# Two early weight loads, earlier blanks, and two vector steps moved, in an encoder layer on eight cores

## The chip, the cores and the metric

One Trainium2 chip; one launch runs the same program on all 8 NeuronCores, each with its own inputs. The cores do not talk to each other. The metric is the device time in microseconds (us) of the slowest core. Before the change three runs took 594.77, 597.07 and 597.89 us (median 597.07).

## The reference, cut to what matters

One transformer-like layer over a prompt of 2048 rows and a sample of 64 rows with a cache of 512 earlier rows. All arrays are float32.

```
h = rms(x, g_pre_mix)
q | k | v | f | B | C | u = split(h @ w_in)
logf = log_sigmoid(f + b_f);  c = cumsum(logf)
attn = softmax(q k^T / 8 + c_q - c_k, causal) @ v          (8 heads of 64)
conv = B * causal_conv3(C * u)                             (512 channels)
x = x + rms(concat(rms(attn, g_attn), rms(conv, g_conv)) @ w_o, g_post_mix)
x = x + rms(relu(rms(x, g_pre_mlp) @ w_up)^2 @ w_down, g_post_mlp)
```

New keys, values, log forget values and the last two convolution rows are outputs too.

## The kernel before, in words

Every core computes keys and values of all rows, and everything else for its own 264 rows (256 of the prompt, 8 of the sample; 282 with the rows that the convolution looks back on). Each float32 product is made as three products of a rounded high part and a low part: ScalarE (ACT) copies the high part, VectorE (DVE) subtracts to get the low part, TensorE (PE) multiplies.

There are four stages, each engine with its own program, held together by counting semaphores.

- KV stage: 17 tiles of rows, index `t` from 0 to 16 (`RT`), the last one the sample. Matmuls stand in `project` (L1289), the turning of keys into columns in `turn_keys` (L1301). `kv_multiplied` counts tiles. SyncE (SP) issues the loads and key stores tile by tile. In turn 6 it loads the value cache, `cache_v`, into `vals_s`; in turns 9 and 10 it loads the first two tiles of the input projection (`load_in(0)` and `load_in(1)`, L423).
- In stage: 16 tiles of `w_in` of 128 output columns (L1369), index `i`: four of queries, then four groups of three (C, u, B of the convolution). `load_in` brings tile `i` to a slot `IN_LO_SLOT[i]`, `in_first` (ACT, L696) makes its high part, `in_rest` (DVE, L1010) its low part in place. `in_multiplied` counts tiles done on PE. Tiles 2 to 8 are loaded when the KV stage is multiplied; then SP waits for the stores of the KV stage, loads the constants of the forget gate (`tri`, `lf`), tile 9, waits for the log forget values (`lf_done`), loads the constants of the attention, tiles 10 to 14, and later the rest. Between the tiles stand small steps: the sample's keys are scaled by ACT (L648) after `in_first(2)` and turned by PE after tile 1; `forget_sums` on DVE (L1066 to L1078) turns the sums that PE makes after tile 5 into `ncum`, which PE turns after tile 7 (L1391); the sample's attention is scored after tile 10 and valued with `cache_v` after tile 13 (L1415). `gate` and `gate_out` are the convolution on DVE. GpSimd (POOL) stores the KV stage's own rows and then sets three blanks (`qz_lo` twice, `qs`), for which the first `query_rest` on DVE waits (`q_blank`, L1019).
- Attention: 8 heads `h` with 8 steps `j` each: PE turns the weights (`turn_weights`, L1474), ACT and DVE make high and low parts (`turned_first` L804, `turned_rest` L1139), PE multiplies with values (`value`, L1488) one head later, and scores a head ahead (L1436 to L1439), which DVE takes (`score`, L1130). The convolution's norm is applied on DVE by four `conv_scaled` (L1164), in the last four steps of head 1. Their input lies in the PSUM bank that `value(1, 0)` writes, so PE waits for all four there.
- Output projection and MLP (L1539, L1590), which the change doesn't touch.

In a DVE program the order is as written: an instruction that waits holds all behind it, and the same holds for SP's queue of DMA issues.

Of the kernel before, what the change touches and what calls it, by code (L numbers as in the profile page):

```python
# [17 lines left out]
F32 = mybir.dt.float32  # L18
# [6 lines left out]
P = 128  # L25
# [3 lines left out]
HEADS, HD = 8, 64  # L29
# [38 lines left out]
IN_BANK = [(i + 3) % 4 for i in range(IN_TILES)]  # L68
IN_LO_SLOT = [i % IN_LO_SLOTS for i in range(IN_TILES)]
Y_TURNED = 5  # L70
# [11 lines left out]
def build_program(nc):  # L82
# [47 lines left out]
    with ctx:  # L130
# [86 lines left out]
        in_hi = r.take("in_hi", [P, IN_SLOTS, KB, P], F32R)  # L217
        in_at = [at_raw, at_raw + TILE] + [r.at + i * TILE for i in range(3)] + [r.at + 5 * TILE + i * TILE for i in range(4)]
        in_raw = [Region(a, TILE).take(f"in_raw{i}", [P, KB, P]) for i, a in enumerate(in_at)]
# [176 lines left out]
        def _(sp):  # L396
# [20 lines left out]
            def load_in(i):  # L417
                s = IN_LO_SLOT[i]
                if 2 <= i < IN_LO_SLOTS:
                    sp.wait_ge(sem("kv_multiplied"), RT + 1)  # L420
                elif i >= 2:
                    sp.wait_ge(sem("in_multiplied"), max(n for n in range(i) if IN_LO_SLOT[n] == s) + 1)
                sp.dma_start(in_raw[s][:, :, :], wt_d[i]).then_inc(sem(f"in_loaded{s}"), 16)  # L423
# [11 lines left out]
            for t in range(RT + 1):  # L435
                if t + 1 <= RT:
                    load_xn(t + 1)
                if 3 <= t + 2 <= RT:
                    load_xt(t + 2)
                if t >= 2:  # L440
                    store_keys(t - 2)
                if t in (9, 10):
                    load_in(t - 9)
                if t == 8:
                    sp.wait_ge(sem("wkv_lo_done"), KB)
                    sp.dma_start(keys_s[:, :, DEC:], cache_k_d).then_inc(sem("cache_k_loaded"), 16)
                if t == 6:
                    sp.wait_ge(sem("h_lo_done"), 1)
                    sp.dma_start(vals_s[:, 1:, :], cache_v_d.rearrange("(c p) f -> p c f", p=P)).then_inc(sem("cache_v_loaded"), 16)


            store_keys(RT - 1)
            for i in range(2, IN_LO_SLOTS):
                load_in(i)
# [7 lines left out]
            for i in range(IN_LO_SLOTS, IN_TILES):  # L462
                load_in(i)
                if i == IN_LO_SLOTS:
                    sp.wait_ge(sem("lf_done"), 2)
                    sp.dma_start(mask[:, :], mask_d).then_inc(sem("att_consts"), 16)
# [76 lines left out]
        def _(pool):  # L543
# [9 lines left out]

            for t in range(RT + 1):
                if t % 2 == 0:
                    n = OWN if t < RT else OWN_S
# [5 lines left out]

            pool.wait_ge(sem("kv_multiplied"), RT + 1)
            for half in range(2):
                pool.memset(qz_lo[half * HD:(half + 1) * HD, 1 - half:HEADS:2, :].bitcast(F32), 0.0).then_inc(sem("q_blank"), 1)
            pool.wait_ge(sem("kv_multiplied"), RT + 1)
            pool.wait_ge(sem("q_blank"), 2)
            pool.memset(qs[:, :, :], 0.0).then_inc(sem("q_blank"), 1)
            pool.wait_ge(sem("kn_stored"), 16 * (GROUPS + 1))
            pool.wait_ge(sem("v_done"), 2 * (RT + 1))  # L570
            pool.wait_ge(sem("q_blank"), 3)
# [338 lines left out]
        def _(dve):  # L910
# [174 lines left out]
            for i in range(IN_TILES):  # L1085
                if i == 6:
                    forget_sums()
# [80 lines left out]
            for h in range(HEADS):  # L1168
                for j in range(STEPS):
# [12 lines left out]
                    if h + 2 < HEADS and j in AFTER:  # L1182
                        score(h + 2, AFTER[j])
                    if h == 1 and j >= STEPS - CJ:
                        conv_scaled(j - (STEPS - CJ))
            value_sum(HEADS - 2)
# [543 lines left out]
```

## Time and profile before

The profiled execution took 596.3 us; its slowest core, core 3, has a span of 594.5 us.

| what | value |
|---|---|
| profiled execution | 596.3 us, span of its slowest core 594.5 us |
| PE busy | 569.6 us (96%) |
| weight loads of PE | 547.7 us (92%) |
| DVE, ACT, POOL busy | 309.0, 299.1, 47.8 us |
| chain that ended last | PE 82%, DMA 7%, DVE 5%, ACT 4%, issue 2% |
| spans of the 8 cores | 587.3 to 594.5 us |
| bytes moved by DMA | 102.24 MB, mean 172 GB/s |

A busy PE is not PE at its peak, but here the matmuls of one tile follow each other without a gap, so that idle time of PE is time of the kernel. The chain that ended last runs over DMA, ACT, DVE and POOL where PE waits for them.

### The profile page before, as it was taken

Reading aid. Unit: us, or ns where it says so; the run is one execution under the profiler, and the core shown is the slowest. Engines: PE = TensorE matmul, PEld = TensorE weight load, DVE = VectorE, ACT = ScalarE, POOL = GpSimd, SP = SyncE. Lnnn points to the kernel's source line nnn. Section 1 sums busy time; section 2 is a strip of 40 time slices with the busy share of each in tenths; the row PEclk is TensorE's granted clock in tenths of the full one; section 3 lists DMA queues with packets and bytes.
Section 4 is the critical chain, followed back from the end, with each engine's and each line's share of the span. In section 5 each row is a group of like instructions: output and inputs, shape, how many; then the busy total and the mean of one; then the engine's idle time right before and its main releaser. Section 6 shows DMA issues by size and latency. Waiting matters only on the chain.

```text
span 594.5 us, 10234 instructions; the slowest of 8 cores (587.3 to 594.5 us)
## 1 busy us (share of the span) xinstructions
PE 569.6 (96%) x4059; PEld 547.7 (92%) x4059; DVE 309.0 (52%) x642; ACT 299.1 (50%) x527; POOL 47.8 (8%) x72
## 2 busy tenths in 40 slices
PE   6999999999999979999779999999999999999997
PEld 6999999999999978877668888999999999999996
DVE  3535352133123149843768887758966664543422
ACT  4653542244235365352647677756966663433512
POOL 0040000000000023100001000421000000000100
PEclk9999999999999999999979999999999999999999
DMA  8926537675553386754994724833665655565402
GB/s 227 310 90 165 163 118 224 191 203 152 169 157 89 99 265 172 252 131 137 244 257 128 227 84 186 259 116 127 207 218 183 189 177 178 162 211 195 143 1 73
DMA packets 44151, 102.24 MB, mean 172 GB/s; under 512 B 5828, under 2 KB 23396, under 8 KB 41800
## 3 DMA queue, kind: packets, MB, share of 16 engines
q1 hardware_dynamic: 42648, 99.58, 55.6%
q0 software_dynamic: 1024, 1.71, 1.0%
q8 instruction: 32, 0.52, 0.3%
q10 hardware_dynamic: 432, 0.30, 0.2%
q14 instruction: 15, 0.12, 0.1%
HBM read 90.40 MB, written 10.65 MB: 170 GB/s over the span
## 4 chain that ended last, share of the span: by engine, by line
PE 82%; DMA 7%; DVE 5%; ACT 4%; issue 2%; POOL 0%; SPq 0%; DVEq 0%; ACTq 0%; POOLq 0%
PE bank L1539 33%; PE bank L1289 28%; PE bank L1369 4%; PE bank L1474 3%; PE bank L1488 3%; DMA k_hl<-klo_scratch 2%; DMA xt_s<-xt 2%; PE bank L1590 2%; PE bank L1436 2%; PE bank L1439 1%; DMA wkv_raw<-wkv 1%; DVE in_lo L1010 1%; DMA in_raw<-wt 1%; PE bank L1301 1%; PE bank L1438 1%
## 5 line engine op out<-in xcount | busy, mean ns | idle before, releaser
L1147 DVE TENSOR_TENSOR w_lo<-raw,w_hi 128x1024 fp32r<-128x1024 f32 x68 | 82.4, 1228 | 51.1 <-ACT w_hi L792 51.0
L1289 PE MATMUL bank<-wkv_hi,xt_hi 128*128 128x384 f32 (+2 forms) x408 | 88.5, 325 | 3.4 <-ACT wkv_hi L675 3.4
L1289 PE MATMUL bank<-wkv_lo,xt_hi 128*128 128x384 f32 (+2 forms) x408 | 86.8, 321 | 0.2 <-DVE wkv_lo L928 0.2
L1289 PE MATMUL bank<-wkv_hi,xt_lo 128*128 128x384 f32 (+2 forms) x384 | 81.4, 320 | 0.0
L792 ACT ACTIVATE w_hi<-raw 128x1024 fp32r<-128x1024 f32 x68 | 70.8, 1054 | 18.1 <-PE bank L1539 16.1
L1289 PEld LDWEIGHTS bank<-wkv_hi,xt_hi 128*128 128x128 f32 x408 | 69.5, 190 | 3.7 <-ACT wkv_hi L675 3.6
L924 DVE TENSOR_TENSOR xt_lo<-xt_s,xt_hi 128x1024 fp32r<-128x1024 f32 x16 | 19.6, 1226 | 101.5 <-ACT xt_hi L625 101.3
L1289 PEld LDWEIGHTS bank<-wkv_lo,xt_hi 128*128 128x128 f32 x408 | 69.6, 189 | 0.5 <-DVE wkv_lo L928 0.5
L625 ACT ACTIVATE xt_hi<-xt_s 128x1024 fp32r<-128x1024 f32 (+1 forms) x17 | 17.6, 1037 | 101.0 <-PE bank L1289 78.6
L1289 PEld LDWEIGHTS bank<-wkv_hi,xt_lo 128*128 128x128 f32 x384 | 65.5, 189 | 0.0
L804 ACT ACTIVATE p_hl<-bank 128x512 fp32r<-128x512 f32 (+3 forms) x64 | 25.2, 409 | 24.6 <-PE bank L1474 24.1
L1139 DVE TENSOR_TENSOR p_hl<-bank,p_hl 128x512 fp32r<-128x512 f32 (+3 forms) x64 | 28.1, 454 | 16.7 <-ACT p_hl L804 16.1
L1539 PE MATMUL bank<-u_hi,w_hi 128*128 128x264 f32 x256 | 36.2, 284 | 0.5 <-DVE a_relu L1252 0.5
L1539 PE MATMUL bank<-u_hi,w_lo 128*128 128x264 f32 x256 | 36.2, 284 | 0.0
L1539 PE MATMUL bank<-u_lo,w_hi 128*128 128x264 f32 x256 | 36.1, 284 | 0.0
L1539 PEld LDWEIGHTS bank<-u_hi,w_hi 128*128 128x128 f32 x256 | 33.1, 188 | 0.7 <-DVE a_relu L1252 0.7
L1488 PE MATMUL bank<-p_hl,v_all 128*128 128x448 f32 (+7 forms) x128 | 30.9, 332 | 2.9 <-DVE o_conv L1164 2.9
L1539 PEld LDWEIGHTS bank<-u_hi,w_lo 128*128 128x128 f32 x256 | 33.1, 188 | 0.0
L1539 PEld LDWEIGHTS bank<-u_lo,w_hi 128*128 128x128 f32 x256 | 33.0, 188 | 0.0
L1539 PE MATMUL bank<-hm_hi,w_hi 128*128 128x264 f32 x224 | 31.8, 284 | 0.0
L1539 PE MATMUL bank<-hm_hi,w_lo 128*128 128x264 f32 x224 | 31.6, 284 | 0.0
L1539 PE MATMUL bank<-hm_lo,w_hi 128*128 128x264 f32 x224 | 31.6, 284 | 0.0
(274 smaller groups left out, 997.8 us busy)
## 6 DMA issues: line engine op xcount, KB each, us to landing
raw<-wt SPq DMA_DIRECT2D x68, 512.0 KB, 4.2
xt_s<-xt SPq DMA_DIRECT2D x16, 512.0 KB, 5.9
xn_s<-xn SPq DMA_DIRECT2D x16, 512.0 KB, 4.3
in_raw<-wt SPq DMA_DIRECT2D x16, 512.0 KB, 7.9
wkv_raw<-wkv SPq DMA_DIRECT2D x8, 516.0 KB, 13.0
khi_scratch<-khi SPq DMA_DIRECT2D x16, 256.0 KB, 5.8
klo_scratch<-klo SPq DMA_DIRECT2D x16, 256.0 KB, 6.2
k_hl<-khi_scratch SPq DMA_DIRECT2D x8, 512.0 KB, 8.9
```

What stands on the lines that cost most here:

```text
L625: act.activation(xt_hi[:, t % 2, :, 0:n], xt[:, t % X_SLOTS, :, 0:n], ACT.Copy).then_inc(sem("xt_hi_done"), 1)
L792: act.activation(w_hi[e % W_SLOTS][:, :, :], raw_tile(e)[:, :, :], ACT.Copy).then_inc(sem("w_hi_done"), 1)
L804: act.activation(p_valid(p_hi, j), bank_valid(T_BANK[turn_entry(h, j) % 3], j), ACT.Copy).then_inc(sem("p_hi_done"), 1)
L924: dve.tensor_tensor(rest, xt[:, t % X_SLOTS, :, 0:n], xt_hi[:, t % 2, :, 0:n].bitcast(F32), ALU.subtract).then_inc(sem("xt_lo_done"), 1)
L1139: dve.tensor_tensor(p_valid(p_lo, j), bank_valid(T_BANK[turn_entry(h, j) % 3], j), p_valid(p_hi, j).bitcast(F32), ALU.subtract).then_inc(s ...
L1147: dve.tensor_tensor(w_lo[e % W_SLOTS][:, :, :], raw_tile(e)[:, :, :], w_hi[e % W_SLOTS][:, :, :].bitcast(F32), ALU.subtract).then_inc(sem( ...
L1289: mm = pe.matmul(b[c][:, 0:W_CUTS[c + 1] - W_CUTS[c]], x[:, t % X_SLOTS if x is xt_lo else t % 2, k, :], w[:, k, W_CUTS[c]:W_CUTS[c + 1]], ...
L1369: mm = pe.matmul(b, w[:, k, :], x[:, k, 0:cols], start=(a == 0 and k == 0), stop=(a == 2 and k == KB - 1))
L1436: pe.matmul(b[:, :], qz_hi[:, h, rows], k_h[:, cols], start=True, stop=False)
L1474: tr = pe.transpose(b[:, at:at + P], score_at(h, a)[:, kb * P:(kb + 1) * P], ident[:, :])
L1488: mm = pe.matmul(o_both[:, :, to], v_all[:, kb, h, :, :].rearrange("p a d -> p (a d)"), p_hl[:, :, at], start=kb == 0, stop=kb == RT - 1)
L1539: mm = pe.matmul(b, w[:, k, :], x[:, at + k, :], start=first and i == 0 and k == ks[0], stop=last and i == 2 and k == ks[-1])
```

## The change

Five edits:

- The slots of the input tiles grow from 9 to 11. Two new ones lie in `vals_s`, where the value cache comes later. Tiles 2 and 3 go there and are loaded in turns 11 and 12 of the KV stage. Tiles 4 to 8 are loaded when the KV stage is multiplied, tile 9 and those after it as before, with other slots.
- The load of `cache_v` moves from turn 6 of the KV stage to SP's queue behind tile 9, after a wait for four multiplied tiles, ahead of the constants of the attention.
- POOL's three blanks move ahead of the last pair of stores (the sample's keys and values); four waits go.
- `forget_sums` stands ahead of `gate(0)` (`i == 5`) rather than behind it (`i == 6`).
- The four `conv_scaled` move from steps 4 to 7 of head 1 to steps 2 to 5.

```
-IN_LO_SLOT = [i % IN_LO_SLOTS for i in range(IN_TILES)]
+IN_LO_SLOT = [0, 1, 2, 3, 4, 5, 6, 9, 10, 0, 1, 7, 8, 4, 5, 6]
+IN_AHEAD = 4
...
+        in_at = [at_raw, at_raw + TILE, at_vs + AD * 4, at_vs + AD * 4 + TILE] + [r.at + i * TILE for i in range(3)] + [r.at + 5 * TILE + i * TILE for i in range(4)]
...
             def load_in(i):
                 s = IN_LO_SLOT[i]
-                if 2 <= i < IN_LO_SLOTS:
+                users = [n for n in range(i) if IN_LO_SLOT[n] == s]
+                if users:
+                    sp.wait_ge(sem("in_multiplied"), users[-1] + 1)
+                elif i >= IN_AHEAD:
                     sp.wait_ge(sem("kv_multiplied"), RT + 1)
                 elif i >= 2:
-                    sp.wait_ge(sem("in_multiplied"), max(n for n in range(i) if IN_LO_SLOT[n] == s) + 1)
+                    sp.wait_ge(sem("h_lo_done"), 1)
...
-                if t in (9, 10):
+                if t in (9, 10, 11, 12):
                     load_in(t - 9)
...
-                if t == 6:
-                    sp.wait_ge(sem("h_lo_done"), 1)
-                    sp.dma_start(vals_s[:, 1:, :], cache_v_d.rearrange("(c p) f -> p c f", p=P)).then_inc(sem("cache_v_loaded"), 16)
...
-            for i in range(2, IN_LO_SLOTS):
+            for i in range(IN_AHEAD, IN_LO_SLOTS):
                 load_in(i)
...
                 if i == IN_LO_SLOTS:
+                    sp.wait_ge(sem("in_multiplied"), IN_AHEAD)
+                    sp.dma_start(vals_s[:, 1:, :], cache_v_d.rearrange("(c p) f -> p c f", p=P)).then_inc(sem("cache_v_loaded"), 16)
                     sp.wait_ge(sem("lf_done"), 2)
...
             for t in range(RT + 1):
+                if t == RT:
+                    pool.wait_ge(sem("kv_multiplied"), RT + 1)
+                    for half in range(2):
+                        pool.memset(qz_lo[half * HD:(half + 1) * HD, 1 - half:HEADS:2, :].bitcast(F32), 0.0).then_inc(sem("q_blank"), 1)
+                    pool.wait_ge(sem("q_blank"), 2)
+                    pool.memset(qs[:, :, :], 0.0).then_inc(sem("q_blank"), 1)
...
-                if i == 6:
+                if i == 5:
                     forget_sums()
...
-                    if h == 1 and j >= STEPS - CJ:
-                        conv_scaled(j - (STEPS - CJ))
+                    if h == 1 and 2 <= j < 2 + CJ:
+                        conv_scaled(j - 2)
```

## Rows read from the trace of the kernel before

**Rows 1.** Page, busy time by engine: busy us (share of the span) x instructions
```profile
PE 569.6 (96%) x4059; PEld 547.7 (92%) x4059; DVE 309.0 (52%) x642; ACT 299.1 (50%) x527; POOL 47.8 (8%) x72
```
**Rows 2.** Spans of the cores: us from first to last instruction, mean granted clock
```profile
core 2: 587.3 us, clock 0.997
core 3: 594.5 us, clock 0.990
```
**Rows 3.** Waits of PE, core 3: engine line waited for: us in total, times, longest
```profile
PE bank L1301 <- ACT kn L648: 3.0, 1, 3.0
...
PE bank L1369 <- DVE in_lo L1010: 1.2, 1, 1.2
...
PE bank L1391 <- DVE ncum L1078: 1.0, 1, 1.0
...
PE bank L1436 <- DMA k_hl<-klo_scratch: 0.3, 1, 0.3
```
**Rows 4.** Timeline of PE, 195 to 285 us: start, us, operation [idle before <-releaser]
```profile
214.48 1.15 PE L1369 MATMUL bank<-h_hi,in_lo 128*128 128x264 f32 x8
218.60 0.46 PE L1301 MATMUL bank<-ident_c,kn 64*128 64x64 f32 x4 [2.98 <-ACT kn L648]
```
**Rows 5.** Timeline of ACT, 195 to 285 us
```profile
210.65 1.15 ACT L638 ACTIVATE s_rows<-bank 64x384 f32<-64x384 f32 x3
216.70 1.06 ACT L696 ACTIVATE in_hi<-in_raw 128x1024 fp32r<-128x1024 f32 x1 [4.90 <-DMA in_raw<-wt]
217.66 0.89 ACT L648 ACTIVATE kn<-s_rows,rstd 64x256 f32<-64x256 f32 x2
...
242.65 1.07 ACT L696 ACTIVATE in_hi<-in_raw 128x1024 fp32r<-128x1024 f32 x1 [1.00 <-DMA in_raw<-wt]
```
**Rows 6.** Timeline of POOL, 195 to 285 us
```profile
220.45 1.98 POOL L565 MEMSET qz_lo<- 64x1024 f32 x2
```
**Rows 7.** Timeline of DVE, 195 to 285 us
```profile
211.80 1.35 DVE L965 TENSOR_TENSOR s_rows<-bank,s_rows 64x384 f32<-64x384 f32 x3
...
222.98 0.42 DVE L1019 SCALAR_TENSOR_TENSOR qz_lo<-bank,qz_hi 64x256 fp32r<-64x256 f32 x1 [3.31 <-POOL qs L568]
...
239.86 0.07 DVE L1069 MEMSET before_s<- 128x8 f32 x1
...
242.01 0.17 DVE L1078 SCALAR_TENSOR_TENSOR ncum<-bank,before_s 128x32 f32<-128x32 f32 x1
```
**Rows 8.** Timeline of PE, 275 to 335 us, core 3: values of heads 1 and 2 begin
```profile
306.83 1.19 PE L1488 MATMUL bank<-p_hl,v_all 128*128 128x512 f32 x2 [2.88 <-DVE o_conv L1164]
...
318.92 0.70 PE L1488 MATMUL bank<-p_hl,v_all 128*128 128x512 f32 x2
```
**Rows 9.** Timeline of DVE, 275 to 335 us, core 3
```profile
303.58 0.36 DVE L1139 TENSOR_TENSOR p_hl<-bank,p_hl 128x192 fp32r<-128x192 f32 x1 [1.32 <-ACT p_hl L804]
...
304.46 0.48 DVE L1164 SCALAR_TENSOR_TENSOR o_conv<-o_conv,par_c,bank 128x264 f32<-128x264 f32 x1
...
306.20 0.48 DVE L1164 SCALAR_TENSOR_TENSOR o_conv<-o_conv,par_c,bank 128x264 f32<-128x264 f32 x1
```
**Rows 10.** Core 3 by stretch: busy us (x) of PE, PEld, DVE, ACT, POOL; PEclk; DMA; GB/s
```profile
307.00:313.00 6.00, 6.00 (x19) 4.93 (x20) 2.42 (x7) 2.08 (x4) 0.00 (x0) 0.52 0.85 214
```
**Rows 11.** Core 5, the same stretch
```profile
307.00:313.00 6.00, 5.99 (x40) 5.34 (x39) 5.82 (x19) 4.98 (x8) 1.75 (x1) 1.00 0.73 164
```
**Rows 12.** Core 5, timeline of PE: values of heads 1 and 2 begin
```profile
304.90 0.70 PE L1488 MATMUL bank<-p_hl,v_all 128*128 128x512 f32 x2 [2.88 <-DVE o_conv L1164]
...
314.26 0.70 PE L1488 MATMUL bank<-p_hl,v_all 128*128 128x512 f32 x2
```
**Rows 13.** Core 5, waits of PE
```profile
PE bank L1436 <- DMA k_hl<-klo_scratch: 1.0, 1, 1.0
```
**Rows 14.** DMA issues of the whole span: out<-in, count, KB each, median us to landing
```profile
vals_s<-cache_v SPq DMA_DIRECT2D x1, 1024.0 KB, 8.7
```
**Rows 15.** Tile in_raw, core 3: its 16 loads, last line of the answer
```profile
DMA to landing us min/median/max: 4.3/7.9/11.8
```

More of the change, by code:

```diff
@@ L217, in build_program @@
         in_hi = r.take("in_hi", [P, IN_SLOTS, KB, P], F32R)
-        in_at = [at_raw, at_raw + TILE] + [r.at + i * TILE for i in range(3)] + [r.at + 5 * TILE + i * TILE for i in range(4)]
+        in_at = [at_raw, at_raw + TILE, at_vs + AD * 4, at_vs + AD * 4 + TILE] + [r.at + i * TILE for i in range(3)] + [r.at + 5 * TILE + i * TILE for i in range(4)]
         in_raw = [Region(a, TILE).take(f"in_raw{i}", [P, KB, P]) for i, a in enumerate(in_at)]
@@ L561, in _ @@
                     pool.dma_start(v_out[t // 2] if t < RT else vs_out, src).then_inc(sem("v_stored"), 16)
[L563 to L570, printed above, removed]
             pool.wait_ge(sem("q_blank"), 3)
```

## The prediction

> **What bounds the kernel now.** I began with the page: PE is busy in 569.6 of 594.5 us, more than all others [rows 1], and the matmuls don't get fewer. What can be won is idle time of PE and time at the lower clock. The cores then show a spread: the slowest, core 3, has 594.5 us at a granted clock of 0.990, core 2 has 587.3 us at 0.997 [rows 2]; the metric is the slowest. The view of PE's waits on core 3 names each stall that I use with its releaser [rows 3], and the timelines say where it stands. In the in stage PE has ended tile 1 when it stands 2.98 us until ACT has scaled the sample's keys [rows 4]; ACT came to those keys late, because it copies tile 2 first and sat 4.90 us until that tile's DMA had landed [rows 5]. Then 1.2 us for the low part of tile 3 and 1.0 us for `ncum` [rows 3]. In the attention PE stands 2.88 us ahead of `value(1, 0)` for the last `conv_scaled` [rows 8], and behind that stall the granted clock is 0.52 between 307 and 313 us [rows 10], mostly the lower of its two levels (1.2 of 2.4 GHz). These are all the places where the edits can act; the MLP is untouched.
>
> **Tiles 2 and 3 early.** They now land during the KV stage, so ACT needn't wait at 211.80, where its copies of the sample's rows end (210.65 + 1.15). It copies tile 2 (1.06 us) to 212.86 and scales the keys (0.89 us) to 213.75 [rows 5]. The keys also need DVE's sums of those rows, three from 211.80 to 213.15, the second of them about 212.7 [rows 7]. PE ends tile 1 at 214.48 + 1.15 = 215.63 [rows 4]: 1.9 us of slack, and the 2.98 us go. What is late next would be tile 4. It is now the first of the burst that starts when the KV stage is multiplied, as tile 2 was; tile 2's copy could start at 216.70 [rows 5], and ACT comes to tile 4 at about 216.8 (keys, two query copies of 0.4 each, a tile copy, two more, and the sample's keys out). So nothing is lost. In the KV stage the two loads come in turns 11 and 12, where `cache_v` of the same total size goes from turn 6; tiles 0 and 1 are already loaded in turns 9 and 10, and the waits show no KV stall on a load there, so I cost them at nothing; if that cover were gone, a row tile would land a fraction of 8.7 us late [rows 14].
>
> **Blanks ahead of the stores.** They take POOL from 220.45 to about 222.9, and DVE waited 3.31 us for the last of them at 222.98 [rows 6, 7]. They now start when the KV stage is multiplied, about 209.4, and end by 211.9, before the sample's keys (213.75) that the store behind them waits for, so the stores lose nothing. DVE's query work starts as soon as ACT's copies are there, about 215.1, eight us sooner. With it the low part of tile 3 is made by 217.4 while PE, now at tile 2 from 216.1, wants it at 221: the 1.21 us of L1369 go [rows 3]. Two chains are released with it: the log forget values, and SP's queue, where the constants stand behind the sample's last stores. The log forget values come about 7 us sooner and the constants about 4.
>
> **`forget_sums` first.** It takes 242.18 - 239.86 = 2.3 us on DVE [rows 7]. PE, from 216.1 on without a stall, ends tile 5 at 228.3 and the forget sums at 230.4 (three passes to a tile, 0.99 us apart for query tiles and 1.05 for the wider ones of the convolution, and sums of 2.1 us, read from PE's timeline like [rows 4]). DVE, early by then, waits for the sums some 2 us with `gate(0)` and the low parts of tiles 8 and 9 queued behind it: sums to 232.7, gate (2.4 us) to 235.1, tile 8's low part to 236.3. PE wants `ncum` at 236.6, after tile 7, and tile 8's low part at 239: the 1.04 us of L1391 go and nothing new waits, with 2.7 us to spare. Together the in stage gains 2.98 + 1.21 + 1.04 = 5.23 us.
>
> **`cache_v` later.** It is wanted after tile 13, about 261; it is issued at about 222, and it took 8.7 us in the KV stage [rows 14]: 30 us of slack. Queued behind it on SP are the constants of the attention, tiles 10 to 14 and the sample's decay rows. Before, ACT waited 1.00 us for tile 10 at 242.65 [rows 5], with no wait of PE, as PE wanted it at 248.6. That load is issued right behind the constants, and they behind `lf_done`, which comes 7 us sooner: it lands about 235 to 236, and PE wants it at 243.
> The Trainium skill, page "DMA: Bandwidth & Descriptors", section "Queues, rings and completion order", says that each DMA engine takes descriptors in ring order, so the megabyte of `cache_v` would be moved before all that is issued after it. By that rule tile 10 would land up to 8.7 us later, at 244, and the sum would be 2 us worse; this is the third rival below.
>
> **`conv_scaled` two steps sooner.** Each costs DVE about 0.45 us. The first two now fall where DVE waits for ACT (1.32 us idle ahead of 303.58) [rows 9], the third too. What sets 303.58 is ACT's long exponential, which the moved steps don't feed, so it stays. The fourth stands behind the score at 303.58 + 0.88, where the second stood before: it ends at 304.46 + 0.48 = 304.94 in place of 306.68 (306.20 + 0.48). PE started 0.15 us behind that, so `value(1, 0)` starts at 305.09, not 306.83 [rows 8]: 1.74 us. Some 1.1 us of stall stay. The two low parts that now stand behind a `conv_scaled` are up to 0.75 us later; PE has that stall to take it from. Bounds: 0 if the delays run through to PE, 2.88 if the wait is gone.
>
> **The clock.** On core 3 the step from head 1's values to head 2's lasted 318.92 - 306.83 = 12.09 us [rows 8]. On core 5 the same stall of 2.88 us left the clock at 1.00 [rows 11], and the same step lasted 314.26 - 304.90 = 9.36 us [rows 12]. So the lower clock costs core 3 12.09 - 9.36 = 2.73 us, and it comes with that stall on some cores and not on others. With 1.1 us left of it I take the clock as full. Bounds: 0 to 2.73 won.
>
> **The keys of head 2.** Core 3 waited 0.3 us for them [rows 3], core 5 1.0 [rows 13]. Slow cores gain more in the in stage than quick ones, which had no stall of 2.98, so cores will load at more nearly the same time; I take core 5's value and charge 0.7 us (bounds 0 and 1.0).
> The Trainium skill, page "HBM Reference", section "Specifications (TRN2)", says that two cores of a domain share its bandwidth, a rule against this change: by it the catching up is paid for in loads. No run here shows yet how much; without the charge the sum would be 586.6.
>
> **The sum.** 596.3 (profiled execution: 594.5 of span and 1.8 around it) - 5.23 - 1.74 - 2.73 + 0.7 = 587.3 us. The median of the runs shown, 597.07, is 0.8 above the profiled one; I leave the sum as it is, as what varies between cores and runs here is mostly the stall and clock that go. Check from the other side: core 2, without the long stall or a clock loss of that size, has 587.3 us; it gains at least the 1.74 and most of 2.25 (1.21 + 1.04), so it ends at or under 584 and core 3 still sets the time.
>
> **The rivals.**
> 1. The convolution's stall only changes its place, and the clock still falls. For it: the moved steps stand between low parts that PE waits for. Against it: the exponential covers them. Then 1.74 and 2.73 are lost in part or whole: 589 to 591.8, middle 590.5.
> 2. The stall behind tile 1 isn't won as a whole: the keys still come late (they need DVE's sums and SP's store as well), or PE waits for tile 4, whose landing and need stand within 0.1 us. Half of 5.23 is lost: about 590.
> 3. Tile 10 and the constants land behind `cache_v`: 2 us at most, 589.3. The in stage's other waits are the same.
> 4. Slower: SP's wait for four tiles ahead of `cache_v`, in its one queue. It decides from the point where tile 10 lands after 242; each us more is a us of PE, also for tiles 11 to 14 behind it. To be slower than before it must land after 251, 15 us later than worked out; 598 us and more. The trace has nothing near it: no input tile took longer than 11.8 us from issue to landing [rows 15].
> 5. Rivals 1 and 2 together: 593.
>
> **How the numbers follow.** Forecast 0.60; rival 1 0.15; rivals 2 and 3 0.15; rival 5 0.04, half of it above 594.1; rival 4 0.03; a faster case, with no stall at all left at `value(1, 0)` and no charge for head 2's keys (585.5 and less), 0.03. Half a per cent, 3.0 us, is about what a measurement of this kernel can tell from no change. So faster 0.94, same 0.03, slower 0.03. The range: the lower end is all stalls and the charge gone with a little more, 584.8; the upper end holds rival 3 and most of 1 and 2, 591.5.
>
> **What would show it.** Right: no wait on L648 and on L1078 in PE's list; ACT copies tile 2 at about 211.8; POOL's blanks end before 212.5; in stage 5 us shorter on core 3; the wait on L1164 near 1 us and not 2.9; granted clock 1.00 between heads 1 and 3 on all cores; cores nearer each other. Wrong: a new wait of PE on `in_raw` copies of tiles 4 to 10; a wait on low parts of the weights in head 1 of over 1 us; a fall of the clock in the same place.

## The result and the profile after

The changed kernel is faster: the ratio to the kernel before is 0.9892 with a 95% interval of 0.9866 to 0.9919, which puts it at 590.6 us beside 597.07. (Ratios here leave out executions in which the cores of a die ran a long stretch at a lower clock; the profiled execution of the run with blanks and sums both undone is such a one, and only its in stage is used, which is the same on all its cores.) Its profiled execution took 588.82 us, 7.5 us less than the 596.3 of before; it is the quickest of the four that the ratio uses. The forecast was 587.3, in a range of 584.8 to 591.5. So the direction and the range held, but the forecast asked for 1.5 us more than the profiled execution gave, and for 3.3 us more than the 590.6: of the 9.8 us between 597.07 and the forecast, 6.5 came.

The view of the cores (span from first to last instruction, mean granted clock), which answers [rows 2]:

```profile
core 0: 580.8 us, clock 0.998
core 1: 586.6 us, clock 0.994
core 2: 586.1 us, clock 0.994
core 3: 584.4 us, clock 0.993
core 4: 585.6 us, clock 0.993
core 5: 583.6 us, clock 0.996
core 6: 587.0 us, clock 0.991
core 7: 581.1 us, clock 0.999
```

All cores are shorter, but they came hardly nearer each other, which I had expected: 6.2 us lie between the quickest and the slowest, 7.2 before. Core 3, the slowest before, is now at 584.4, and core 6 sets the time. For an account I split a core's span in four, read off PE's timeline: the start of the in stage, its length, the attention (from the last matmul of the in stage to the last matmul with values), and the rest.

| kernel, core | start of in stage | in stage | attention | rest | span |
|---|---|---|---|---|---|
| before, core 3 (slowest) | 209.3 | 68.1 | 87.3 | 229.7 | 594.5 |
| forecast for it | 209.3 | 62.9 | 83.5 | 229.7 | 585.5 |
| before, core 6 | 209.2 | 67.7 | 85.8 | 229.7 | 592.5 |
| after, core 6 (slowest) | 209.1 | 62.4 | 85.9 | 229.7 | 587.0 |
| after, core 1 | 208.7 | 65.5 | 82.6 | 229.8 | 586.6 |
| after, core 0 | 206.5 | 62.3 | 82.3 | 229.7 | 580.8 |

The in stage is 62.3 or 62.4 us long on six cores; 62.9 was forecast for core 3. The attention came out as forecast on cores 0, 1, 4 and 7 (82.3 to 82.6; 82.8 without the charge for head 2's keys), takes 84.7 to 85.3 on cores 2, 3 and 5, and gained nothing on core 6. PE's waits on core 6 (engine, line and what it waited for: us in total, times, longest) show what is gone and what is new. They answer [rows 3]:

```profile
PE bank L1436 <- DMA k_hl<-klo_scratch: 1.8, 1, 1.8
...
PE bank L1488 <- DVE o_conv L1164: 0.9, 1, 0.9
```

L1301, L1369 and L1391 have no longer a row on `kn`, `in_lo` or `ncum` on any core, and `conv_scaled` costs 0.9 and not 2.9. But there is now a wait of 1.8 us for the keys of head 2, which core 6 didn't have before, and the clock falls behind it. Two lines of core 6's timeline of PE (start, us, operation, idle time before it and its releaser), and by stretch (busy us and count of PE, PEld, DVE, ACT, POOL; granted clock; DMA share; GB/s) core 6 and then core 0, which has no such wait:

```profile
288.26 0.47 PE L1436 MATMUL bank<-k_hl,qz_hi 128*128 128x512 f32 x1 [1.76 <-DMA k_hl<-klo_scratch]
...
290.38 1.20 PE L1488 MATMUL bank<-p_hl,v_all 128*128 128x512 f32 x2
```
```profile
289.00:293.00 4.00, 4.00 (x16) 3.22 (x15) 1.81 (x6) 1.03 (x3) 0.00 (x0) 0.57 0.63 180
```
```profile
289.00:293.00 4.00, 3.32 (x25) 2.98 (x24) 3.92 (x13) 3.04 (x6) 0.00 (x0) 1.00 1.05 266
```

0.57 is mostly the lower of the two levels (1.2 GHz), and a pair of value matmuls takes 1.20 us there in place of 0.70. The place between heads 1 and 2 where the clock fell before [rows 10] is at 1.00 on all cores now; the fall has moved to head 0, on cores 2, 3, 5 and 6, whose waits for the keys are 1.1, 1.1, 0.6 and 1.8 us. The other cores wait 0.3 or nothing and have none. On core 6 wait and clock cost 85.9 - 82.3 = 3.6 us, 1.8 each.

Core 1 has another new wait, and a fall behind it (its waits, its PE timeline, and its stretch 231 to 236 us):

```profile
PE bank L1380 <- issue: 1.4, 1, 1.4
```
```profile
229.26 1.08 PE L1380 MATMUL bank<-lf,tri_c 128*128 128x64 f32 x8 [1.45 <-issue]
...
231.39 1.81 PE L1369 MATMUL bank<-h_hi,in_hi 128*128 128x264 f32 x8
```
```profile
231.00:236.00 5.00, 5.00 (x29) 5.00 (x30) 3.96 (x26) 0.00 (x0) 0.00 (x0) 0.66 0.85 224
```

"issue" says only that the profile names no releaser. The matmul reads `lf`, and PE waits there for two DMAs on one semaphore, `tri` and the forget values of the cache; the second was issued at 221.38 and took 7.8 us (row in the experiment with `cache_v` below), so it landed at 229.2, 0.1 us before the matmul. Wait and fall cost core 1 65.5 - 62.3 = 3.2 us. On core 4 the same wait is 0.7.

### The profile page after: what moved, and what is told of

Same layout as the page of the kernel before. It is cut to its first block, busy times and chain, and to the rows that moved or that the text cites. A ratio compares the mean times of both kernels' runs of the same rounds, so it can differ in the third digit from the quotient of the medians.

```text
span 587.0 us, 10232 instructions; the slowest of 8 cores (580.8 to 587.0 us)
## 1 busy us (share of the span) xinstructions
PE 568.8 (97%) x4059; PEld 548.0 (93%) x4059; DVE 308.6 (53%) x642; ACT 299.0 (51%) x527; POOL 46.8 (8%) x72
## 4 chain that ended last, share of the span: by engine, by line
PE 92%; DMA 4%; ACT 2%; DVE 1%; issue 1%; SPq 0%; ACTq 0%
PE bank L1539 33%; PE bank L1289 33%; PE bank L1369 8%; PE bank L1474 3%; PE bank L1488 3%; DMA k_hl<-klo_scratch 2%; PE bank L1590 2%; PE bank L1436 2%; PE bank L1439 1%; DMA wkv_raw<-wkv 1%; PE bank L1301 1%; PE bank L1438 1%; PE bank L1415 1%; PE bank L1401 1%; PE bank L1499 1%
## 5 line engine op out<-in xcount | busy, mean ns | idle before, releaser
L625 ACT ACTIVATE xt_hi<-xt_s 128x1024 fp32r<-128x1024 f32 (+1 forms) x17 | 17.6, 1036 | 101.4 <-PE bank L1289 84.7
L1139 DVE TENSOR_TENSOR p_hl<-bank,p_hl 128x512 fp32r<-128x512 f32 (+3 forms) x64 | 28.2, 454 | 14.3 <-ACT p_hl L804 13.7
```

The source lines that it names most:

```text
L625: act.activation(xt_hi[:, t % 2, :, 0:n], xt[:, t % X_SLOTS, :, 0:n], ACT.Copy).then_inc(sem("xt_hi_done"), 1)
L1139: dve.tensor_tensor(p_valid(p_lo, j), bank_valid(T_BANK[turn_entry(h, j) % 3], j), p_valid(p_hi, j).bitcast(F32), ALU.subtract).then_inc(s ...
```

## The experiments

The theory to test: the forecast's steps are right, and what is missing are these two loads and the clock behind them. The rivals: single edits gave nothing, or took back what others gave. The sizes below are read as in the table above; line numbers in the variants' rows are shifted by one or two.

**One edit undone: the convolution's norm.**

```
-                    if h == 1 and 2 <= j < 2 + CJ:
-                        conv_scaled(j - 2)
+                    if h == 1 and j >= STEPS - CJ:
+                        conv_scaled(j - (STEPS - CJ))
```

> The changed kernel with the four conv_scaled back in steps 4 to 7 of head 1. Theory (the move is worth its stall and the clock behind it): PE waits 2.9 us for L1164 on all cores, the granted clock falls between heads 1 and 2 on most cores, and the slowest core loses 2 to 5 us against the changed kernel: 592.5 to 595 us, ratio to the kernel before 0.992 to 0.997. Rival (the long exponential sets the step from head 1 to head 2, the stall only moves): the time of the changed kernel, ratio 0.989.

Ratio to before 0.9950 [0.9926, 0.9975], so 0.6% is lost. The wait is 2.9 us on all cores, the attention 84.1 to 86.7 us, and on five cores the clock falls again behind it. Not all of the loss need be this edit's: core 4, the slowest here with 591.0 us, has an in stage of 67.6 us, with a wait of 2.0 us for the constants. Core 0, waits of PE and the stretch behind:

```profile
PE bank L1488 <- DVE o_conv L1164: 2.9, 1, 2.9
```
```profile
300.00:306.00 6.00, 6.00 (x25) 5.04 (x24) 3.62 (x10) 3.04 (x7) 0.00 (x0) 0.68 0.60 126
```

**The same edit alone**, on the kernel before:

```
-                    if h == 1 and j >= STEPS - CJ:
-                        conv_scaled(j - (STEPS - CJ))
+                    if h == 1 and 2 <= j < 2 + CJ:
+                        conv_scaled(j - 2)
```

> The kernel before with nothing but the four conv_scaled moved to steps 2 to 5 of head 1. Theory (the move takes 2 us of stall and the lower clock behind it on every core): PE waits 0.9 us for L1164 and not 2.9, no fall of the clock between heads 1 and 2, the attention takes 82.3 to 83 us on cores that don't wait for the keys of head 2 (85.2 to 87.3 before); ratio 0.993 to 0.996. Rival (the clock only falls at another place of the attention): the attention takes 84 us and more on most cores, ratio 0.998.

Ratio 0.9933 [0.9903, 0.9963]. The wait is 0.9 us everywhere, no clock falls between heads 1 and 2, the attention is 82.3 to 83.5 us on seven cores, and the in stage stays at 64.9 to 67.4. Core 5 has 85.5, with a wait of 1.5 us for head 2's keys and a fall behind it: that wait needs neither early tiles nor a late `cache_v`. The two runs agree on this edit: some 0.6 to 0.7% of the 1.1%.

**Tiles 2 and 3 loaded late again**, all else as changed:

```
                 elif i >= 2:
+                    sp.wait_ge(sem("kv_multiplied"), RT + 1)
                     sp.wait_ge(sem("h_lo_done"), 1)
...
-                if t in (9, 10, 11, 12):
+                if t in (9, 10):
...
-            for i in range(IN_AHEAD, IN_LO_SLOTS):
+            for i in range(2, IN_LO_SLOTS):
```

> The changed kernel with input tiles 2 and 3 loaded when the KV stage is multiplied, as before, into the new slots. Theory (the early tiles take away the stall behind tile 1): PE waits for ACT kn L648 by 1.5 to 3 us on the cores whose loads are slow and not at all on the quick ones; the slowest core loses 2 to 3 us: about 593, ratio 0.993. Rival (what the early tiles win on a slow core is paid back in the loads of head 2's keys, since cores then load together): L648 comes back but the wait for the keys of head 2 and the clock's fall behind it shrink by as much, and the time stays near 590.5, ratio 0.989.

Ratio 0.9911 [0.9890, 0.9933] against 0.9892 [0.9866, 0.9919]: no difference that these intervals can tell. The wait of L1301 for `kn` came back with 1.4 to 2.0 us on cores 1, 2, 4 and 7 (0.3 on core 5), as on core 1:

```profile
PE bank L1302 <- ACT kn L649: 2.0, 1, 2.0
```

The in stages of those four are 64.7 to 67.2 us, with some other waits in them. But the attention is now 82.3 to 83.2 on all cores; only core 7 waits for head 2's keys (0.7 us), and no clock falls there. So the early tiles give some 3 us to the slow cores' in stage, and between these two profiles about as much was taken back in the attention. That is the rival I had named for this run, and it is what the forecast's charge of 0.7 us was to cover. That the early tiles cause the wait is not shown: the run with the blanks put back (below) has them too, and its attention is 82.3 to 83.1 us, with waits of at most 0.6 us for these keys and no fall.

**Head 2's keys issued ahead of its `c` rows.** PE needs the keys first; the row load is a megabyte.

```
-            for h in range(3):
+            for h in range(2):
                 load_scores(h)
             load_keys(2)
+            load_scores(2)
```

> The changed kernel with the keys of head 2 issued ahead of the 1 MB of decay rows of head 2, not behind them. Theory (what is missing of the forecast is PE's wait for those keys, 0.3 to 1.8 us on five cores, and the lower clock right behind it): no wait of PE on these keys, granted clock 1.00 through heads 0 to 2 on all cores, the slowest core 2 to 3.5 us faster than the changed kernel: about 587.5, ratio 0.983. Rival 1 (the clock falls there for PE's other short stalls of head 0, 1.3 and 1.4 us): the wait goes, the fall stays, 1.5 us won, 589. Rival 2 (the decay rows become late instead and DVE waits for them): no gain, 590.5.

Ratio 0.9847 [0.9830, 0.9864], below the changed kernel's. The attention takes 82.3 to 82.4 us on all 8 cores, with no wait for keys and no fall; so the falls in head 0 hung on this wait, and not on PE's other short stalls there, which stay. DMA issues on core 6 (out<-in, count, KB, us from issue to landing), of the changed kernel and of this one:

```profile
score_c<-ncum_scratch SPq DMA_DIRECT2D x1, 1024.0 KB, 10.0
k_hl<-khi_scratch SPq DMA_DIRECT2D x1, 512.0 KB, 11.5
k_hl<-klo_scratch SPq DMA_DIRECT2D x1, 512.0 KB, 13.5
```
```profile
k_hl<-khi_scratch SPq DMA_DIRECT2D x1, 512.0 KB, 6.2
k_hl<-klo_scratch SPq DMA_DIRECT2D x1, 512.0 KB, 7.9
```

The low half of the keys takes 5.6 us less from issue to landing without its megabyte in front. The same values at core 6 show the clock's share (PE timeline and stretch; compare 1.20 and 0.57 above):

```profile
287.37 0.71 PE L1489 MATMUL bank<-p_hl,v_all 128*128 128x512 f32 x2
```
```profile
289.00:293.00 4.00, 4.00 (x26) 3.48 (x25) 3.92 (x13) 2.48 (x5) 0.00 (x0) 1.00 0.78 272
```

**The same order on the kernel before**, and nothing else of the change:

```
-            for h in range(3):
+            for h in range(2):
                 load_scores(h)
             load_keys(2)
+            load_scores(2)
```

> The kernel before with the keys of head 2 issued ahead of the decay rows of head 2. Theory (the wait for these keys is a result of the change: before, the cores of a pair came to the attention 3 to 5 us apart, and two of eight waited, 0.3 and 1.0 us): the wait goes, the time stays within noise, ratio 0.998 to 1.000. Rival (the order of the two loads is worth the same on both kernels): ratio 0.9955.

Ratio 0.9995 [0.9970, 1.0019]: nothing. There was little to win: before, only cores 3 and 5 waited for these keys, 0.3 and 1.0 us, and the clock didn't fall behind it. The later stall for `o_conv` doesn't take such a wait in. PE on core 0 and core 5 of the kernel before:

```profile
287.03 0.44 PE L1474 MATMUL bank<-ident_c,score_a 128*128 128x128 f32 x2 [1.44 <-DVE p_hl L1139]
...
301.31 0.70 PE L1488 MATMUL bank<-p_hl,v_all 128*128 128x512 f32 x2 [2.88 <-DVE o_conv L1164]
```
```profile
289.48 0.44 PE L1474 MATMUL bank<-ident_c,score_a 128*128 128x128 f32 x2 [1.43 <-DVE p_hl L1139]
```

From there to `value(1, 0)` core 0 takes 14.28 us and core 5, whose values begin at 304.90 [rows 12], 15.42: its wait comes on top. In this run the keys' wait is gone, and six cores take 14.3 us; but on cores 5 and 6 DVE waits for a row load of the next head, and PE's stall for `o_conv` grows from 2.9 to 3.9 and 3.6 us. DVE on core 5:

```profile
302.04 0.69 DVE L1131 CUSTOM_DVE_ANT_0 score_a<-bank,score_a 128x512 f32<-128x512 f32 x1 [0.94 <-DMA score_a<-ncum_scratch]
```

Whether the new order made that load late is open; with the same order on the changed kernel no core has this wait.

**Keys first, and the norm ahead of head 0.** Three `conv_scaled` stand before the attention's loop, the fourth in head 0:

```
+            for j in range(CJ - 1):
+                conv_scaled(j)
...
-                    if h == 1 and 2 <= j < 2 + CJ:
-                        conv_scaled(j - 2)
+                    if h == 0 and j == FOLD_AT:
+                        conv_scaled(CJ - 1)
```

> As the run with the keys of head 2 first, and three conv_scaled stand ahead of head 0, where DVE waits 1.5 us, the fourth in step 4 of head 0. Theory (the rest of the stall is DVE's order alone): PE's wait for L1164 of 0.9 us goes and nothing takes its place; 0.9 us less than the run with the keys first: about 586.5, ratio 0.982. Rival (the early low parts of head 0 come later by 0.5 to 1.3 us and PE waits for them): no gain over that run.

Ratio 0.9804 [0.9780, 0.9827], median 584.78 us. The wait for `o_conv` is gone and the attention takes 80.9 to 81.1 us on seven cores: 1.4 less. Of it 0.9 is this wait and 0.3 PE's waits for `p_hl` (2.8 before, 2.5 now, on most cores); the last 0.2 I didn't follow.

**`cache_v` behind tile 14** in SP's queue, all else as changed:

```
                 if i == IN_LO_SLOTS:
-                    sp.wait_ge(sem("in_multiplied"), IN_AHEAD)
-                    sp.dma_start(vals_s[:, 1:, :], cache_v_d...)
                     sp.wait_ge(sem("lf_done"), 2)
...
+                if i == 14:
+                    sp.wait_ge(sem("in_multiplied"), IN_AHEAD)
+                    sp.dma_start(vals_s[:, 1:, :], cache_v_d...)
```

> The changed kernel with the load of cache_v behind tile 14 in SP's queue, not behind tile 9. Theory (the megabyte of cache_v, issued 1 us behind the cache's log forget values, takes the engines from them and holds back what is issued later): those values land 4 to 5 us after their issue and not 6.5 to 8, PE's wait L1380 <- issue of up to 2.0 us on slow cores goes, tile 10 lands 8 to 10 us after its issue and not 11 to 13; 1 to 2 us less than the changed kernel, ratio 0.986. Rival (the values are late because they are issued late, behind the stores of the sample's rows, and because the two cores of a pair load together): the wait and its size stay, only tile 10 lands sooner, which nothing waits for; ratio 0.989.

Ratio 0.9862 [0.9832, 0.9891], not told apart from the changed kernel's, but the wait for the cache's forget values is gone on all cores and the in stage is 62.2 to 62.3 us on all 8. DMA issues on core 1 from 221 to 222 us, first of the changed kernel, then of this one:

```profile
tri_c<-tri SPq DMA_DIRECT2D x1, 384.0 KB, 5.8
lf<-cache_f SPq DMA_DIRECT2D x1, 16.0 KB, 7.8
```
```profile
tri_c<-tri SPq DMA_DIRECT2D x1, 384.0 KB, 3.4
...
lf<-cache_f SPq DMA_DIRECT2D x1, 16.0 KB, 3.6
```

In the changed kernel `cache_v` is issued 1.0 us behind these two, and still they take longer. But not on every core: the small load takes 5.8 to 7.8 us on cores 1, 2, 4 and 6, which come late to the in stage, and 3.1 to 3.4 on the others, 2.7 to 4.0 on all with `cache_v` last. This run moved the megabyte on all cores at once, so it doesn't tell whether a late core suffers from its own or from another core's. The profiles with the queue as in the changed kernel point at the neighbour's. Take cores 0 and 1, 2 and 3, 4 and 5, 6 and 7 as pairs: in 23 of 24 pairs (the changed kernel and the runs with the norm back, keys first, keys and norm first, blanks back and sums back) the core that issues the small load later, counted from its own start, takes longer, 4.6 to 8.2 us, and its partner 2.8 to 4.2 (4.4 and 4.7 in the one that differs), though every core has its own megabyte 1.0 to 1.4 us behind. It isn't lateness as such. With the sums back, core 6 issues it at 221.19 and core 0 at 220.86, but core 6 is ahead of its partner and core 0 is not; first core 6, then core 0:

```profile
lf<-cache_f SPq DMA_DIRECT2D x1, 16.0 KB, 3.0
```
```profile
lf<-cache_f SPq DMA_DIRECT2D x1, 16.0 KB, 6.2
```

So a core's own megabyte a microsecond behind doesn't make the small load slow by itself. That the partner's does fits these rows, but no run moved one core's alone, and times of two cores each count from their own start.

What costs time on cores 1, 4 and 7 of this run is the wait for head 2's keys, 0.9 to 1.0 us, with a fall behind it (core 5 waits 0.8 without one). Core 3, the slowest with 587.9 us, has no such wait: it began the in stage only at 213.2.

Tile 10 answers the third rival. ACT's timeline on core 6 of the changed kernel:

```profile
239.89 1.06 ACT L696 ACTIVATE in_hi<-in_raw 128x1024 fp32r<-128x1024 f32 x1 [3.04 <-DMA in_raw<-wt]
```

It landed at 239.9, 10.9 us after its issue at 228.97, where I had 235 to 236 for the landing on a core that starts as late as this one; with `cache_v` last it takes 6.7 to 9.6 us, 7.9 on core 6.
The Trainium skill, page "DMA: Bandwidth & Descriptors", section "Queues, rings and completion order", has each DMA engine take descriptors in ring order, and by it I had given tile 10 up to 244. The tile was late in that direction, by 4 us and not 8; PE waited for it on no core.

**The forget gate's constants issued early**, on the kernel with keys and norm first: both loads go behind tile 6, with two of the waits that stood ahead of them. The other waits stay behind the burst of tiles, and ACT waits for the last stores of the keys by itself.

```
+                if i == IN_AHEAD + 2:
+                    sp.wait_ge(sem("ssq_done"), RT + 1)
+                    sp.wait_ge(sem("kt_stored"), 32 * RT)
+                    sp.dma_start(tri[:, :, :], tri_d)...
+                    sp.dma_start(lf[:, RT + 1:, :], cache_f_d...)...
...
                 if i == 8:
                     act.wait_ge(sem("ncum_turned"), 1)
+                    act.wait_ge(sem("kn_stored"), 16 * (GROUPS + 1))
```

> As the run with the keys first and conv_scaled ahead, and the two constants of the forget sums (tri and the cache's log forget values) are issued behind tile 6, once the key stores of the KV stage have landed, and no longer behind the stores of the sample's rows. Theory (on cores with slow loads PE now waits 0.6 to 2.0 us ahead of the forget sums for the second of these constants, shown as L1380 <- issue, and the clock falls behind it): that wait goes on all cores, the in stage takes 62.3 to 62.7 us on all cores, no fall of the clock between 215 and 240 us, and the slowest core gains 1 to 3 us: 583 us, ratio 0.977. Rival (the constants only trade places with tiles 7 and 8, which then come late to ACT): a wait of the same size at a tile, no gain, ratio 0.980.

Ratio 0.9811 [0.9790, 0.9831], as without it (0.9804). The wait on these constants is gone on all cores, but cores 1 and 3 now wait 0.6 and 1.2 us for tiles that land later. It moved a wait.

**The blanks behind the stores again**, with the two waits for the sample's rows (the change took out three waits of POOL in all; the third, a second one for the same count, stays out):

```
-                if t == RT:
-                    pool.wait_ge(sem("kv_multiplied"), RT + 1)
-                    ... the three blanks ...
...
+            pool.wait_ge(sem("kv_multiplied"), RT + 1)
+            ... the three blanks ...
+            pool.wait_ge(sem("kn_stored"), 16 * (GROUPS + 1))
+            pool.wait_ge(sem("v_done"), 2 * (RT + 1))
```

> The changed kernel with POOL's three blanks behind the sample's stores, as before. Theory (with the keys early the blanks would end at 218.5 in place of 211.6, DVE's query work starts there, and the log forget values come 4 us later, after PE's tile 5): PE waits 0.5 to 1.5 us ahead of the forget sums on all cores, or for the low part of tile 3; about 1 us more, ratio 0.991. Rival (the blanks are covered by the early tiles): no wait on any core that the changed kernel doesn't have, ratio 0.989.

Ratio 0.9884 [0.9848, 0.9919]: no loss. DVE waits for the blanks as it did in [rows 7], seven us sooner, and no wait of PE on `in_lo` or `ncum` comes of it. Core 2, DVE's timeline:

```profile
215.83 0.42 DVE L1020 SCALAR_TENSOR_TENSOR qz_lo<-bank,qz_hi 64x256 fp32r<-64x256 f32 x1 [3.24 <-POOL qs L569]
```

The in stage is 62.3 to 62.4 us on the quick cores.

**`forget_sums` behind `gate(0)` again:**

```
-                if i == 5:
+                if i == 6:
                     forget_sums()
```

> The changed kernel with forget_sums behind gate(0), as before. Theory (the 1.04 us of L1391 were a result of DVE's late start; with the blanks early, DVE has gate(0) and a low part done by 233.7 and ncum by 236.0, when PE wants it): a wait of at most 0.3 us, no difference in time, ratio 0.989. Rival (the forecast's reading: the order of the two steps is what the 1.04 us hang on): PE waits about 1 us on L1391 on all cores, ratio 0.991.

Ratio 0.9878 [0.9850, 0.9906]: no loss, no wait on `ncum`.

**Both of these again:**

```
-                if t == RT:
-                    ... wait and blanks, put behind the stores as above ...
...
-                if i == 5:
+                if i == 6:
                     forget_sums()
```

> The changed kernel with both the blanks and forget_sums as before: early tiles, the late cache_v and the conv_scaled stay. Theory (with the blanks late DVE has no idle time from its first query step to the forget sums, so that gate(0) and a low part ahead of them, 3.6 us, make ncum late: each of the two edits hides the other's loss): PE waits 0.5 to 1 us on L1391 on all cores, the in stage takes about 63 us on quick cores where it takes 62.3 in either single run; ratio 0.990. Rival (the early tiles alone free DVE enough): 62.3 us, no wait on L1391, ratio 0.988.

Ratio 0.9907 [0.9872, 0.9943]. Now the wait is there, 0.4 to 0.9 us on all 8 cores, and every in stage takes 63.4 us in place of 62.3 (the table's split). Core 0, PE's timeline:

```profile
236.60 0.33 PE L1392 MATMUL bank<-ident_c,ncum 128*128 128x128 f32 x1 [0.82 <-DVE ncum L1079]
```

Each of the two edits covers for the other; together they are worth 1.1 us of in stage. No wait on `in_lo` comes back even here.

**All three repairs** on the changed kernel: keys first, norm ahead, `cache_v` behind tile 14.

```
+                if i == 14:
+                    sp.wait_ge(sem("in_multiplied"), IN_AHEAD)
+                    sp.dma_start(vals_s[:, 1:, :], cache_v_d...)
...
+            load_scores(2)
...
+            for j in range(CJ - 1):
+                conv_scaled(j)
```

> The changed kernel with keys of head 2 first, conv_scaled ahead of head 0, and cache_v behind tile 14. Theory (the three waits that the change left or made are independent): in stage 62.3 to 62.5 us and attention 81.0 us on all eight cores, no fall of the clock between 215 and 360 us; 583.5 us, ratio 0.979. Rival (cache_v now lands among the loads of the attention and holds back the keys of heads 0 and 1, or the sample's values wait for it): a new wait of PE there, ratio 0.981 or more.

Ratio 0.9810 [0.9754, 0.9866], median 584.03 us, the lowest of all. In stage 62.3 and attention 81.0 us on each of the 8 cores, and no fall of the clock between the in stage and the end of the attention. The cores:

```profile
core 3: 579.5 us, clock 0.998
core 4: 582.3 us, clock 0.996
```

These are the quickest and the slowest: 2.8 us apart. They differ in the start of the in stage, 206.3 and 208.9 us, which the KV stage sets and none of these edits touches. Beside the run with keys and norm alone the time is the same within its interval; what the third repair shows is in the table's terms, not in the ratio.

## Why the prediction was right, and where it wasn't

**Early tiles.** Forecast: ACT goes on at 211.80, scales the keys at 213.75, and PE finds them there with 1.9 us to spare. Core 6, ACT's timeline:

```profile
211.45 1.05 ACT L696 ACTIVATE in_hi<-in_raw 128x1024 fp32r<-128x1024 f32 x1
212.63 0.91 ACT L648 ACTIVATE kn<-s_rows,rstd 64x256 f32<-64x256 f32 x2
```

and PE's, which answers [rows 4]:

```profile
215.32 0.46 PE L1301 MATMUL bank<-ident_c,kn 64*128 64x64 f32 x4
```

No wait for the tile, no stall of PE; rival 2 is out, and tile 4 held up nobody. Undoing it brought the stall back. The two loads cost the KV stage nothing that shows, as forecast: the in stage starts at 206.5 to 209.5 us on the 8 cores, before at 206.7 to 209.3.

**Blanks and forget sums.** The times are as forecast (POOL and DVE on core 6, for [rows 6, 7]):

```profile
209.29 1.95 POOL L560 MEMSET qz_lo<- 64x1024 f32 x2 [15.87 <-PE bank L1289]
```
```profile
230.31 0.07 DVE L1069 MEMSET before_s<- 128x8 f32 x1 [1.70 <-PE bank L1388]
...
232.46 0.17 DVE L1078 SCALAR_TENSOR_TENSOR ncum<-bank,before_s 128x32 f32<-128x32 f32 x1
```

The blanks start at 209.3, and DVE waits for PE's sums 1.7 us (forecast some 2) with `ncum` there well before PE wants it. The sum of the in stage held too on six cores, 62.3 to 62.9. But its division did not: I gave 1.21 us to the blanks and 1.04 to the forget sums, and each of them undone costs nothing. With the tiles early, DVE has enough slack for one of them. The 1.21 us stayed away even with both undone, and also with the tiles late and the blanks early: either edit takes that stall. The 1.04 us need only one of blanks and sums. The step at fault is reading each stall of the kernel before as the price of the edit that seemed to answer it. The sum didn't suffer, since all were made together.

**The convolution.** 2.88 to about 1.1 was forecast, 0.9 came; 1.74 us were in the sum, 2.0 is what the wait lost. The clock behind that stall stays up, as forecast; rival 1 is out.

**The clock** was the first term mis-sized. I won 2.73 us on the argument that the stall that made it fall was gone. It was gone, but another wait, a head earlier, was followed by a fall as well: about 1.8 us on core 6, 3.6 with its wait. With such a fall on four of 8 cores, the slowest was likely to be one of them.

**Head 2's keys** were the second: 1.0 us in all was charged, 0 to 1.8 came. On core 6 the attention is 85.9 - 83.5 = 2.4 us over the forecast; 0.8 of it is the wait's excess over the 1.0 us and the rest the clock. The in stage gave 0.5 of it back and the start 0.2, which leaves 1.7 us by these rounded terms; between the spans, 585.5 forecast and 587.0 measured, it is 1.5.
The wait itself follows a simple sum that the prediction didn't make. The issue of the load and the start of the matmuls that read it, first of core 6 before, then the issue after:

```profile
280.13 0.61 SPq L504 DMA_DIRECT2D k_hl<-klo_scratch  x1
```
```profile
292.00 0.47 PE L1436 MATMUL bank<-k_hl,qz_hi 128*128 128x512 f32 x1
```
```profile
274.58 0.71 SPq L506 DMA_DIRECT2D k_hl<-klo_scratch  x1
```

PE comes to the keys 11.9 us after the issue of their low half, before (292.00) as after (288.26 - 1.76 = 286.50), and 11.7 to 12.0 us on every core of both kernels. The change moved issue and need together, so it took no slack from this load; PE waits for what the load takes beyond 11.9 us. It took 10.9 to 12.8 us before and 11.5 to 13.5 after. Why it took longer is open: in the runs with blanks or tiles put back it took 10.5 to 12.4.
The Trainium skill, page "HBM Reference", section "Specifications (TRN2)", has the two cores of a domain share its bandwidth, the rule weighed in the prediction. If cores 0 and 1, 2 and 3, and so on are such pairs, the rows don't settle it. In the changed kernel the low halves of these keys, issued 1.9 us apart on cores 2 and 3 (each counted from its own start), took 12.8 and 12.9 us, and 5.4 us apart on cores 0 and 1 11.5 and 11.8, which fits. In the kernel before, they took 10.9 and 11.3 us at 3.4 us apart on cores 0 and 1, and 11.5 and 12.1 at 5.5 us apart on cores 2 and 3, which doesn't. No run changed that distance alone.

**The constants** were a step that I didn't take. I said that they would come about 4 us sooner, and not that PE would want them as much sooner. Core 6 before, the issue of the cache's forget values, their time to landing, and PE's first matmul on them:

```profile
226.22 0.44 SPq L461 DMA_DIRECT2D lf<-cache_f  x1
```
```profile
lf<-cache_f SPq DMA_DIRECT2D x1, 16.0 KB, 3.9
```
```profile
232.32 1.00 PE L1380 MATMUL bank<-lf,tri_c 128*128 128x64 f32 x8
```

They landed at 230.1, 2.2 us ahead of PE. After, they were issued 4.9 us sooner but took 6.5 us, so they landed 2.3 us sooner, at 227.8, while PE came 4.3 us sooner, at 228.02. That used up the slack on core 6, and cost cores 1 and 4 a wait. The prediction had costed `cache_v` only by what is queued behind it.

**The slowest core.** I followed core 3. It came out at 584.4, under the 585.5 of its own forecast, partly because it began the in stage 2.4 us sooner than before. Which cores come late out of the KV stage differs from run to run, so the forecast should have been made for a late core, whichever it is, with each of the two waits charged in full.

**The range.** Its upper end, 591.5, was set for rivals 1 to 3, and none of them cost PE time. That it holds 590.6 is in part luck: what the profiled execution lacks of the forecast is the keys' wait and the fall behind it, which stood in the sum with 0.7 us, and the other three executions, 589.4 to 591.3 us, have no trace.

## What to carry to other kernels

Ask of a stall that goes not only what is late next on its own path, but how much slack each load further on has left: work out when it is issued, how long it took on the slowest core, and when PE comes to it. Here the constants' need moved 4.3 us and their landing 2.3, and head 2's keys had 11.9 us for a load that takes 10.5 to 13.5. Order loads in one queue by who is wanted first, not by size or by loop; here a swap of two lines was worth some 0.45% (0.9892 to 0.9847), and nothing on the kernel before, where the slowest core waited 0.3 us. Two edits that each remove the same lateness should be priced together, and single ones undone on the chip before either is called useful.

## What I had not expected of the hardware

A 16 KB load took 7.8 us on core 1 and 3.1 on core 0, each with its own megabyte issued a microsecond behind it; with the megabyte moved back on all cores it took 3.6 and 2.7. And the size of PE's wait alone doesn't say whether the clock falls behind it: on core 3 before, it stayed up behind the 2.98 us that follow tile 1, while in the changed kernel it fell on core 5 after 0.6 us in head 0. With `cache_v` last it stayed up on core 5 after 0.8 us there and fell on cores 1, 4 and 7 after 0.9 to 1.0; in the kernel before it stayed up on core 5 after 1.0.
